# Sigmoid read straight from PSUM, and the clamp moved behind the gate product, in a mixture-of-experts layer

**Profiler page.** How to read it: one execution, slowest core, us unless ns; L and a number is a source line. 1 busy time by engine, 2 the same in 40 slices (tenths; PEclk the granted TensorE clock), 3 DMA queues, 4 the chain that set the end, 5 groups by cost and what they waited for, 6 DMA issues and landing times.

```text
span 1242.5 us, 40004 instructions
## 1 busy us (share of the span) xinstructions
PE 1147.6 (92%) x17556; PEld 886.8 (71%) x17557; DVE 1148.4 (92%) x870; ACT 933.7 (75%) x823; POOL 503.6 (41%) x69
## 2 busy tenths in 40 slices
PE   5999999999999999999999999999999999999984
PEld 3454556977777777777777777777777777888751
DVE  5855577989999999999999999999999999999987
ACT  4334444878888888888888888888888888888852
POOL 0110400027777776667766666631010011266620
PEclk9999999999999999999999999999999999999998
DMA  9605854999999999999999999999999999999986
GB/s 349 221 9 203 297 189 160 337 349 404 420 417 415 419 416 416 418 416 416 415 418 416 418 412 420 420 416 409 419 413 419 411 410 415 421 415 418 413 330 248
DMA packets 73255, 458.08 MB, mean 369 GB/s; under 512 B 10076, under 2 KB 10588, under 8 KB 23632
## 3 DMA queue, kind: packets, MB, share of 16 engines
q1 hardware_dynamic: 68480, 445.30, 88.5%
q0 software_dynamic: 3472, 8.21, 1.7%
q10 hardware_dynamic: 1152, 2.19, 0.6%
HBM read 443.26 MB, written 24.77 MB: 377 GB/s over the span
## 4 chain that ended last, share of the span: by engine, by line
PE 45%; DVE 32%; issue 19%; ACT 3%; DMA 1%; DVEq 0%; SPq 0%; ACTq 0%
DVE ring L416 22%; PE ps L437 16%; PE ps L473 11%; PE ps L1130 8%; PE ps L430 3%; PE ps L1233 3%; ACT ring L413 1%; DVE arena L503 1%; DVE arena L506 1%; DVE arena L518 1%; DVE arena L509 1%; DVE arena L512 1%; DMA ring<-in_w_in_dram 1%; PE ps L1170 1%; PE ps L458 1%
## 5 line engine op out<-in xcount | busy, mean ns | idle before, releaser
L495 POOL DMA_INDIRECT planes<-arena,slot_row x31 | 480.5, 15502 | 568.4 <-ACT arena L525 568.4
L416 DVE SCALAR_TENSOR_TENSOR ring<-ring 128x2048 f16<-128x2048 f32 x290 | 660.0, 2333 | 5.9 <-ACT ring L413 5.3
L413 ACT ACTIVATE ring<-ring 128x2048 f16<-128x2048 f32 x290 | 544.0, 1905 | 47.3 <-DMA ring<-in_w_gu_dram 25.4
L437 PE MATMUL ps<-arena,ring 128*128 128x88 f16 x12288 | 505.7, 205 | 44.4 <-issue 24.2
L437 PEld LDWEIGHTS ps<-arena,ring 128*128 128x128 f16 x12288 | 489.2, 100 | 54.5 <-issue 37.9
L473 PE MATMUL ps<-ring,arena 128*88 128x512 f16 x1536 | 338.9, 380 | 4.1 <-DVE arena L518 2.6
L473 PEld LDWEIGHTS ps<-ring,arena 128*88 128x88 f16 x1536 | 182.3, 121 | 147.1 <-issue 6.3
L416 DVE SCALAR_TENSOR_TENSOR ring<-arena,ring 128x2048 f16<-128x2048 f32 x94 | 215.7, 2334 | 1.2 <-ACT ring L413 1.1
L413 ACT ACTIVATE ring<-arena 128x2048 f16<-128x2048 f32 x94 | 178.3, 1905 | 9.1 <-DMA arena<-in_w_gu_dram 6.5
L430 PE MATMUL ps<-arena 128*128 128x88 f16 x2048 | 92.1, 205 | 8.3 <-issue 8.0
L430 PEld LDWEIGHTS ps<-arena 128*128 128x128 f16 x2048 | 84.5, 100 | 10.1 <-issue 10.0
(11 more groups left out here) (161 smaller groups left out, 600.9 us busy)
## 6 DMA issues: line engine op xcount, KB each, us to landing
ring<-in_w_gu_dram SPq DMA_DIRECT2D x194, 1024.0 KB, 12.1
ring<-in_w_down_dram SPq DMA_DIRECT2D x96, 1024.0 KB, 11.8
arena<-in_w_gu_dram SPq DMA_DIRECT2D x62, 1024.0 KB
arena<-in_w_down_dram SPq DMA_DIRECT2D x32, 1024.0 KB
ring<-in_w_in_dram SPq DMA_DIRECT2D x4, 2048.0 KB, 12.6
ring<-planes SPq DMA_DIRECT2D x6, 1024.0 KB, 10.0
ring<-in_w_out_dram SPq DMA_DIRECT2D x2, 2048.0 KB, 8.4
arena<-in_x_dram SPq DMA_DIRECT2D x4, 512.0 KB, 11.5
```

The costliest lines, as they stand in the source:

```text
L413: return act.activation(split_of(slot)[:, 0, :], raw(r), ACT.Copy, scale=SCALE_W)
L416: return dve.scalar_tensor_tensor(split_of(slot)[:, 1, :], raw(r), SCALE_W, split_of(slot)[:, 0, :], ALU.mult, ALU.subtract)
L437: mm = pe.matmul(o, w[:, i, cols], src[:, j, k, :], start=start and n == 0, stop=stop and n == 2, skip_group_check=True)
L495: return pool.indirect_dma_start(out=planes, out_offset=bass.IndirectOffsetOnAxis(ap=rows, axis=0), in_=y_row[0:SCAT, :], in_offset=None, ...
```

**Timings so far.**

| What | Value |
| --- | --- |
| median of 3 runs | 1244.47 us (1243.4 to 1245.21) |
| span of the profiled execution | 1242.5 us |
| TensorE (PE) busy | 1147.6 us, 92% |
| VectorE (DVE) busy | 1148.4 us, 92% |
| ScalarE (ACT) busy | 933.7 us, 75% |
| GpSimd (POOL) busy | 503.6 us, 41% |
| moved by DMA | 458.08 MB, mean 369 GB/s |

**Computes.**

```python
gu = xblk @ w_gu[e] + b_gu[e]
x_glu = jnp.minimum(gu[:, :F], 7.0)
x_lin = jnp.clip(gu[:, F:], -7.0, 7.0)
act = x_glu * jax.nn.sigmoid(1.702 * x_glu) * (x_lin + 1.0)
return act @ w_down[e] + b_down[e]
```

**Modification.** ScalarE takes the sigmoid of the unclamped gate from PSUM (`act_glu`) into SBUF. VectorE clamps the linear half with the bias already raised by one (`dve_lin`), multiplies the gate in PSUM by the sigmoid (`dve_gate`), clamps that product at `GLU_MAX`, the value of the product at the limit, and multiplies it by the linear half in one instruction (`dve_prod`). The scale that `dve_act32` applied goes into `act_ah` and `dve_al`. The gate of GU is thus read twice, and the next bias matmuls wait for `gate_taken` as well as `gu_taken`. ScalarE's sigmoid moves ahead of high part 1, VectorE's `multiplied` behind low part 1. GpSimd adds one to the linear bias once, before the experts.

```diff
+GLU_MAX = LIMIT / (1.0 + math.exp(-ALPHA * LIMIT)) / UNSCALE
+ACT_SCALE = SCALE_A * UNSCALE * UNSCALE
...
-        def dve_glu(dve):
-            return dve.tensor_scalar(gub[:, :, 0], GU[:, :, 0:2 * CAP], LIM, UNSCALE, ALU.min, ALU.mult)
+        def act_glu(act):
+            return act.activation(gub[:, 0], GU[:, 0:2, :], ACT.Sigmoid, scale=ALPHA * UNSCALE)
+
+        def dve_gate(dve):
+            return dve.tensor_tensor(gub[:, 0], GU[:, 0:2, :], gub[:, 0], ALU.mult)
...
-            return dve.tensor_scalar(gub[:, :, 1], GU[:, :, 2 * CAP:4 * CAP], LIM, -LIM, ALU.min, ALU.max)
+            return dve.tensor_scalar(gub[:, 1], GU[:, 2:4, :], (1.0 + LIMIT) / UNSCALE, (1.0 - LIMIT) / UNSCALE,
+                                     ALU.min, ALU.max)
...
-            return dve.scalar_tensor_tensor(gub[:, :, 1], gub[:, :, 1], 1.0 / UNSCALE, gub[:, :, 0], ALU.add, ALU.mult)
-
-        def dve_act32(dve):
-            return dve.scalar_tensor_tensor(gub[:, :, 1], gub[:, :, 1], SCALE_A * UNSCALE, sig, ALU.mult, ALU.mult)
+            return dve.scalar_tensor_tensor(gub[:, 1], gub[:, 0], GLU_MAX, gub[:, 1], ALU.min, ALU.mult)
...
-            return dve.tensor_tensor(actT[:, 1].rearrange("p (b j) c -> p b (j c)", b=GB), gub[:, :, 1],
-                                     actT[:, 0].rearrange("p (b j) c -> p b (j c)", b=GB), ALU.subtract)
+            return dve.scalar_tensor_tensor(act_parts(1), gub[:, 1], ACT_SCALE, act_parts(0), ALU.mult, ALU.subtract)
...
-        def act_sig(act):
-            return act.activation(sig, gub[:, :, 0], ACT.Sigmoid, scale=ALPHA)
...
+            pool.wait_ge(bgu_loaded, 32)
+            pool.tensor_scalar(bgu_raw[:, F:2 * F], bgu_raw[:, F:2 * F], 1.0, None, ALU.add).then_inc(bgu_shifted, 1)
...
                 if not last:
                     slots(s)
+                glu(s - 1, nth(s - 1, GU_CH))
                 high(h, q, 1)
-                sigmoid(s - 1)
                 high(h, q, 2)
...
                 pe.wait_ge(gu_taken, s)
+                pe.wait_ge(gate_taken, s)
                 pe_bias(pe, s)
...
-                dve_glu(dve).then_inc(glu_ready, 1)
                 dve_lin(dve).then_inc(gu_taken, 1)
 
             def multiplied(e):
                 dve.wait_ge(glu_ready, e + 1)
+                dve_gate(dve).then_inc(gate_taken, 1)
+                dve.wait_ge(gate_taken, e + 1)
                 dve.wait_ge(gu_taken, e + 1)
                 dve_prod(dve).then_inc(prod_ready, 1)
-
-            def activated(e):
-                dve.wait_ge(prod_ready, e + 1)
-                dve.wait_ge(sig_ready, e + 1)
-                dve_act32(dve).then_inc(act32_ready, 1)
...
                 low(h, q, 0)
+                low(h, q, 1)
                 multiplied(s - 1)
-                low(h, q, 1)
                 low(h, q, 2)
-                activated(s - 1)
                 low(h, q, 3)
```

More of the change, by code:

```diff
@@ L21 @@
+import math
 from contextlib import ExitStack
@@ L129, in build_program @@
         actT = reg_h[:, 1408:1408 + KD * CAP].bitcast(F16).rearrange("p (i k c) -> p i k c", i=2, k=KD)
-        gub = reg_h[:, 2112:2112 + NF * CAP].rearrange("p (b h c) -> p b h c", b=GB, h=2)
-        sig = reg_d[:, 1024:1024 + KD * CAP].rearrange("p (b c) -> p b c", b=GB)
+        gub = reg_h[:, 2112:2112 + NF * CAP].rearrange("p (h b c) -> p h b c", h=2, b=2)
         y_row = reg_p[:, 1024:2048]
@@ L249, in build_program @@
         consts_made = sem("consts_made")
+        bgu_shifted = sem("bgu_shifted")
         bgu_high = sem("bgu_high")
@@ L304, in build_program @@
         low_ready = sem("low_ready")
-        act32_ready = sem("act32_ready")
         ah_ready = sem("ah_ready")
@@ L312, in build_program @@
         glu_ready = sem("glu_ready")
+        gate_taken = sem("gate_taken")
         prod_ready = sem("prod_ready")
-        sig_ready = sem("sig_ready")
         act_ready = sem("act_ready")
@@ L327, in build_program @@
         more = {k: sem(f"more_{k}") for k in ("high", "low", "used", "onehot", "gathered", "xT",
-                                              "glu", "lin", "prod", "sig", "act32", "ah", "act",
+                                              "glu", "gate", "lin", "prod", "ah", "act",
                                               "row", "stored", "meta_done", "meta", "pad")}
@@ L452, in gu_cols @@
         def gu_cols(b, j):
-            return every_other(F * (j // 2) + 2 * b * P + j % 2)
+            f = PER * (b % 2) + j
+            return every_other(F * (b // 2) + 2 * (f // 2) * P + f % 2)
         def pe_bias(pe, e):
@@ L498, in pool_scatter, with act_parts @@
                                            bounds_check=ROWS_K - 1, oob_is_err=False)
-        LIM = LIMIT / UNSCALE
-        def dve_glu(dve):
-            return dve.tensor_scalar(gub[:, :, 0], GU[:, :, 0:2 * CAP], LIM, UNSCALE, ALU.min, ALU.mult)
+        def act_parts(i):
+            return actT[:, i].rearrange("p (b j) c -> p b (j c)", b=2)
+        def act_glu(act):
+            return act.activation(gub[:, 0], GU[:, 0:2, :], ACT.Sigmoid, scale=ALPHA * UNSCALE)
+        def dve_gate(dve):
+            return dve.tensor_tensor(gub[:, 0], GU[:, 0:2, :], gub[:, 0], ALU.mult)
         def dve_lin(dve):
-            return dve.tensor_scalar(gub[:, :, 1], GU[:, :, 2 * CAP:4 * CAP], LIM, -LIM, ALU.min, ALU.max)
+            return dve.tensor_scalar(gub[:, 1], GU[:, 2:4, :], (1.0 + LIMIT) / UNSCALE, (1.0 - LIMIT) / UNSCALE,
+                                     ALU.min, ALU.max)
         def dve_prod(dve):
-            return dve.scalar_tensor_tensor(gub[:, :, 1], gub[:, :, 1], 1.0 / UNSCALE, gub[:, :, 0], ALU.add, ALU.mult)
-        def dve_act32(dve):
-            return dve.scalar_tensor_tensor(gub[:, :, 1], gub[:, :, 1], SCALE_A * UNSCALE, sig, ALU.mult, ALU.mult)
+            return dve.scalar_tensor_tensor(gub[:, 1], gub[:, 0], GLU_MAX, gub[:, 1], ALU.min, ALU.mult)
         def act_ah(act):
-            return act.activation(actT[:, 0].rearrange("p (b j) c -> p b (j c)", b=GB), gub[:, :, 1], ACT.Copy)
+            return act.activation(act_parts(0), gub[:, 1], ACT.Copy, scale=ACT_SCALE)
         def dve_al(dve):
-            return dve.tensor_tensor(actT[:, 1].rearrange("p (b j) c -> p b (j c)", b=GB), gub[:, :, 1],
-                                     actT[:, 0].rearrange("p (b j) c -> p b (j c)", b=GB), ALU.subtract)
-        def act_sig(act):
-            return act.activation(sig, gub[:, :, 0], ACT.Sigmoid, scale=ALPHA)
+            return dve.scalar_tensor_tensor(act_parts(1), gub[:, 1], ACT_SCALE, act_parts(0), ALU.mult, ALU.subtract)
         def act_row(act, half, rows, scale):
@@ L939, in _ @@
                     act.wait_ge(bgu_loaded, 32)
+                    act.wait_ge(bgu_shifted, 1)
                     act.activation(bgu_parts[0:64, :], bgu_raw, ACT.Copy, scale=SCALE_W).then_inc(bgu_high, 1)
@@ L975, in finish_rows, with glu @@
                     act_row(act, half, y_row, slot_gate[0:CAP, bass.ds(e, 1)]).then_inc(row_ready, 1)
-            def sigmoid(e):
-                act.wait_ge(glu_ready, e + 1)
-                act_sig(act).then_inc(sig_ready, 1)
+            def glu(e, done, first=False):
+                act.wait_ge(chunk_used, done)
+                if not first:
+                    act.wait_ge(prod_ready, e)
+                act_glu(act).then_inc(glu_ready, 1)
             def act_high_part(e):
-                act.wait_ge(act32_ready, e + 1)
+                act.wait_ge(prod_ready, e + 1)
                 act_ah(act).then_inc(ah_ready, 1)
@@ L1017, in _ @@
             slots(1)
+            glu(0, GU_CH, first=True)
             high(0, 1, 5)
-            sigmoid(0)
             high(0, 1, 6)
@@ L1034, in _ @@
             stage(E // 2 - 1, 1, last=True)
-            sigmoid(E - 1)
+            glu(E - 1, nth(E - 1, GU_CH))
             high(E // 2, 0, 0)
@@ L1069, in one @@
                     more_high(c)
-                act.wait_ge(more["glu"], n)
-                act_sig(act).then_inc(more["sig"], 1)
-                act.wait_ge(more["act32"], n)
+                act.wait_ge(more["used"], CH * (n - 1) + GU_CH)
+                act_glu(act).then_inc(more["glu"], 1)
+                act.wait_ge(more["prod"], n)
                 act_ah(act).then_inc(more["ah"], 1)
@@ L1084, in skip @@
                 act.sem_inc(more["high"], CH)
-                for k in ("meta", "sig", "ah"):
+                for k in ("meta", "glu", "ah"):
                     act.sem_inc(more[k], 1)
@@ L1350, in _ @@
             pe.wait_ge(gu_taken, 1)
+            pe.wait_ge(gate_taken, 1)
             pe_bias(pe, 1)
@@ L1373, in _ @@
             pe.wait_ge(gu_taken, E)
+            pe.wait_ge(gate_taken, E)
             for t in range(NT):
@@ L1781, in _ @@
             low(0, 1, 4)
+            low(0, 1, 5)
             multiplied(0)
-            low(0, 1, 5)
-            activated(0)
             low(0, 1, 6)
@@ L1801, in _ @@
             multiplied(E - 1)
-            activated(E - 1)
```

(8 more changed lines are left out.)

**Estimate beforehand.** VectorE was taken as the bound until it caught up with the loads, which would then set 30.7 us per expert: about 9 us saved over 31 experts plus about 1 us at the end, giving 1236 us, range 1220 to 1246.

**Outcome.** Slower: a run takes 0.68% more time than it did.

The changed kernel took 1252.11 us (1250.13 to 1252.93, 4 runs), the kernel before 1243.93 us (1242.85 to 1245.21, 4 runs). The ratio is 1.0068, 95% interval 1.0056 to 1.0081: 8.2 us slower.

What follows compares the result with a forecast made beforehand.

Steps and rivals of the forecast that it cites:

- TensorE should hardly wait.: Bias matmuls in the expert loop: GU freed at 670.7 us, next bias matmuls started at 670.98, TensorE 188.68 of 200 us busy.
- The way to a slower kernel that the prediction named: Gate behind three low parts frees GU late; TensorE loses 0.3 us per expert, giving 1250 us; slower had chance 0.10.
- VectorE sets the old loop, at 30.9 us per expert: Middle of the kernel: VectorE never pauses; twelve low parts, five steps and a one-hot sum to about 30.9 us.
- measured period: Expert loop of the old kernel: (1158.59 - 662.45) / 16 = 31.0 us, said to match VectorE's 30.9 us.
- 0.80 us saved per expert: VectorE in the loop: one of five steps goes, 0.80 us, 31 times: 25 us if only VectorE counted.
- The loads take over, leaving 9 us: Expert loop: VectorE catches up with loads, whose rate sets 31.0 x 417 / 421 = 30.7 us; about 9 us saved.
- About 1 us at the end: End of the last expert, loads done: the shorter VectorE chain gives about 1 us.

**Why the prediction was wrong.**

The forecast was 1236 us, range 1220 to 1246, faster with a chance of 0.65; the kernel took 1252.11 us against 1243.93.

**The main cause.** The changed kernel frees the gate and up tile in PSUM (GU) only after three low parts (VectorE's share of splitting the weights) and the gate product that stands behind them. In the loop over the experts TensorE has the previous expert's down matmuls to do in that time. Between the first and the second expert it has none: it stood idle for 9.18 us, not 2.27, and then ran its next 336 matmuls, at a mean granted clock of 0.69 from 244 to 252 us, in 15.38 us; with the hand-over made early they ran at full clock and took 13.47. With this one hand-over made early again, and all else of the change kept, the kernel took 1243.33 us, 8.8 us less than with the change whole and level with before. With a late hand-over alone put into the old kernel, it took 1248.91 us, 5.3 us more than its 1243.64.

**The step that failed: "TensorE should hardly wait."** That the later release of GU would fit was worked out for one steady expert (freed at 670.7 us, needed at 670.98) and taken to hold for all. In the loop it nearly held: all waits of the bias matmuls for VectorE came to 16.6 us, 9.18 of them at the first hand-over, and with the 7.4 us that are left the 30 experts behind it still took 924.7 us against 925.5. The trace of before already showed that the first hand-over was different: there TensorE waited 2.27 us for the tile at 237.66, so each microsecond of a later release had to count. The way to a slower kernel that the prediction named, 0.3 us lost in every expert, gave nearly the right time (1250 us) by luck: the 8 us were lost once. Its own sum doesn't give that time either, as 31 times 0.3 us on 1244.47 is 1254 us.

**VectorE sets the old loop, at 30.9 us per expert: right for experts 2 to 19.** They took 30.86 us, and with an eighth fewer bytes to load all of them up to expert 30 did. But eight of the later ones took 31.16 us on average: even there the loads had begun to hold it. The prediction's "measured period" of 31.0 us was a mean over experts of both kinds, and so seemed to confirm one limit alone.

**0.80 us saved per expert: mis-sized.** While VectorE was the limit the new period was 30.19 us, 0.67 us less. The product starts 0.92 us after the gate (642.35 to 643.27) and not 0.80, which is the difference. It needs the result of the gate directly ahead of it; that this makes the 0.12 us was not tried.

**The loads take over, leaving 9 us: the mechanism was right, the size was wrong.** The prediction took the best slice, 421 GB/s, for what the loads can sustain, against a mean of 417. The changed loop had that only in single slices; its stretches moved 419, 417 and 414 GB/s. From expert 1 to 27 the old kernel averaged 30.95 us, the changed one 30.88, the one with the early first hand-over 30.95: nearly the same, although the last two have 0.67 us less VectorE work per expert. What the faster VectorE won up to expert 10 it gave back afterwards, and 925.5 us for 30 experts became 924.7. The term measures 0.8 us, not 9. That the loads hold it is shown by cutting them: with an eighth fewer bytes the changed kernel did run ahead, 1234.45 us against 1240.36. The Trainium skill, "HBM Reference", Specifications (TRN2), has a lone core's streaming at about 425 GB/s, bounded by its 16 DMA engines. The trace agrees roughly, with 419 GB/s in its fastest stretch of 200 us with a DMA share of 1.01.

**About 1 us at the end: it came, and what follows covered it.** The last expert's first step came 27.61 us after the one before it, against 28.22, and its last down matmuls began 11.90 us later, against 12.34: 1.0 us in all. From there to the end took 45.0 us and not 43.3. The new steps are not needed for that: the old kernel with only a late hand-over took 45.1. In both, TensorE then waited for a transfer (1.36 and 2.50 us) for which it hadn't waited before.

**Why the idle time was not made up.** In the stall the DMA share fell to 0.59 over 8 us, and by 280 us the changed kernel had moved 3.1 MB less than the old one, 7.4 us at 417 GB/s; its span ended 7.4 us later. A loop that runs at the rate of its loads can't win back time in which too few of them ran, however fast VectorE is. The old kernel with only the late hand-over could not win it back either: there VectorE was busy for all of the 540 us from 280 to 820 us.

**What to carry to other kernels.**

When a change frees a shared buffer later, look at each hand-over of it, above all the first: what the waiting engine does meanwhile in the steady loop may be missing there. When two limits lie within a few per cent, compare the mean rate of the second over the whole loop, and not its best slice. Here the changed kernel's first experts were fast (30.19 us each) and its later ones were not (31.22), as one would see when loads that had come ahead are used up. When a step taken off the busiest engine brings nothing, cut the bytes of the loads in a trial: if that makes the removal pay, the loads hold the gain back.

**What the runs showed that was not expected.**

- One wait of 5.3 us more on TensorE, once in 1240 us, was worth 5.3 us at the end, while 30 removed VectorE steps were worth 0.8 us.
- GpSimd's records of its scatter fell from 15502 ns on average (31 of them) to 1774 ns, and its median landing from 26.9 to 9.2 us. The form of the VectorE steps has a part in it: with an eighth fewer bytes to load, VectorE was busy 199.79 of 200 us in the changed kernel and GpSimd only 10.18, in the old one 200.00 and 146.42. But it isn't all: in the old kernel itself eight records in a row, from 831 to 1049 us, took only 1.4 to 4.4 us, in the part in which its VectorE sometimes waited (248.61 of 250 us busy). The Trainium skill, "SBUF — State Buffer", section "SBUF: two separate sides", describes a port pair that VectorE and GpSimd share, with an exclusive lock, so that one can block the other; whether that is at work here was not tried. The long records did not slow the old kernel: with an eighth fewer bytes it ran at 30.86 us per expert with them.
- A low part lasted 2.28 us in the changed kernel and 2.36 us on average in the old one between 400 and 1000 us, while the step from one start to the next stayed at 2.20 us. In the old kernel the record of `dve_lin` grew from 0.88 us at expert 0 to 1.04 at expert 19, while VectorE had no pause, and was 0.88 again at expert 20. So a longer record here is not more work.
